# Gated linear recurrence on 64-token chunks, folded in pairs onto the partitions

## The edit

Chunks are of 64 tokens, ten of them; the two chunks of a pair (`cc`) go to the two partition halves of the score tiles. So level 64 is gone, six levels are left, and a score tile is 64 wide. For each level ScalarE builds one key tile `HG_KM` of forward keys in one half and backward keys in the other half of each span, and `mixed` reads the queries of both directions in one moving pattern, so that one product serves both directions. A level is one step over all chunks with one semaphore count, into alternating groups of four PSUM banks. The recurrence runs over ten chunk states a direction, with the final context state taken in on the way. In the output stage the score part and the state part lie in different PSUM banks, and VectorE adds them.

```diff
+HG_KM = 50
-HG_GROUPS = ((0, 3), (3, NT))
+HG_LEVELS, HG_CHUNKS = 6, 2 * NT
...
+        def hg_score(step, c, e, p):
+
+            bank, col = (0, P * c) if c < 4 else (2, 0)
+            return ps[:, 4 * (step % 2) + bank + e, col + 64 * p:col + 64 * p + 64]
...
TensorE:
+                quarters = [(p, e, cc) for p in range(2) for e in range(2) for cc in range(2)]
+                def mixed(r_, p, t0, m):
+                    a = (HG_QB + p) * T + t0
+                    return W[r_, a:a + 2 * (2 * T + m)].rearrange("p (h z) -> p h z", h=2)[:, :, 0:64].rearrange(
+                        "p h (n b) -> p n h b", b=2 * m)[:, :, :, 0:m]
+                for step in range(1 + HG_LEVELS):
+                    pe.wait_ge(S("hg_qk"), at("hg_qk", l, (1, 2)[step] if step < 2 else 2 * step))
+                    if step:
+                        pe.wait_ge(S("hg_km"), at("hg_km", l, step))
+                    if step >= 2:
+                        pe.wait_ge(S("hg_sf"), at("hg_sf", l, step - 1))
                     for c in range(NT):
-                        for h in range(HEADS):
-                            p, e = divmod(h, 2)
-                            r_, cols = slice(64 * e, 64 * e + 64), slice(c * P, (c + 1) * P)
-                            out = ps[:, 2 * (n % 3) + e, p * P:(p + 1) * P]
...
-                                for k_, q_, half in ((HG_KF, HG_QF, 1), (HG_KB, HG_QB, 0)):
-                                    last = mm(near(out, half), slot(k_ + p)[r_, cols], near(slot(q_ + p)[r_, cols], half),
-                                              start=True, stop=True)
-                        last.then_inc(S("hg_s"), 1)
+                        for p, e, cc in quarters:
+                            t0 = c * P + 64 * cc
...
+                                k_, q_ = slot(HG_KM + p)[rows[e], t0:t0 + 64], mixed(rows[e], p, t0, 1 << (step - 1))
+                            last = mm(hg_score(step, c, e, p)[rows[cc]], k_, q_, start=True, stop=True)
+                    last.then_inc(S("hg_s"), 1)
...
+                        for p, e, cc in quarters:
+                            h = 2 * p + e
+                            last = mm(hg_sum(d, 2 * c + cc, slice(64 * p, 64 * p + 64))[rows[e]],
+                                      khtok[rows[cc], c, 64 * h:64 * h + 64], V_[rows[cc], c, 64 * h:64 * h + 64],
                                       start=True, stop=True)
...
+                    bank = 3 * (c % 2)
+                    for p, e, cc in quarters:
+                        h, t0 = 2 * p + e, c * P + 64 * cc
+                        mm(ps[rows[e], bank + cc, 64 * p:64 * p + 64], V_[rows[cc], c, 64 * h:64 * h + 64],
+                           hg_att(c, e, p)[rows[cc]], start=True, stop=True)
                         for d in range(2):
+                            last = mm(ps[rows[e], bank + 2, P * p + 64 * cc:P * p + 64 * cc + 64], state[d][rows[e], 2 * c + cc, p],
+                                      slot((HG_QF, HG_QB)[d] + p)[rows[e], t0:t0 + 64], start=(d == 0), stop=(d == 1))
...
ScalarE:
+                for i in range(HG_LEVELS):
+                    sc.wait_ge(S("hg_qk"), at("hg_qk", l, 1 + 2 * i))
+                    if i:
+                        sc.wait_ge(S("hg_s"), at("hg_s", l, i + 1))
+                    m = 1 << i
+                    halves_of = lambda ap: ap.rearrange("p (n h m) -> p n h m", h=2, m=m)
+                    for d in range(2):
+                        last = copy(halves_of(slot(HG_KM, 2))[:, :, d], halves_of(slot((HG_KF, HG_KB)[d], 2))[:, :, d])
+                    last.then_inc(S("hg_km"), 1)
...
VectorE:
+                def longer(m):
+                    view = lambda ap: ap.rearrange("p (n h m) -> p n h m", h=2, m=m)
+                    whole = lambda d, half: view(decay[d])[:, :, half, 0:1]
+                    wide = lambda d, half: whole(d, half).to_broadcast([P, T // m, m])
+                    for d, k_ in enumerate((kf, kb)):
+                        last = tt(view(k_)[:, :, d], view(k_)[:, :, d], wide(d, 1 - d), ALU.mult)
+                    last.then_inc(S("hg_qk"), 1)
+                    for d, q_ in enumerate((qf, qb)):
+                        last = tt(view(q_)[:, :, 1 - d], view(q_)[:, :, 1 - d], wide(d, d), ALU.mult)
                     last.then_inc(S("hg_qk"), 1)
...
+                for step in range(1 + HG_LEVELS):
+                    ve.wait_ge(S("hg_s"), at("hg_s", l, step + 1))
+                    if step:
+                        longer(1 << (step - 1))
+                    bank = 4 * (step % 2)
+                    for dst, src in ((many, ps[:, bank:bank + 2, 0:512]), (few, ps[:, bank + 2:bank + 4, 0:P])):
...
+                            last = v.copy_predicated(
+                                dst, mask[step - 1].bitcast(U32)[:, None, None, :].to_broadcast(whole_set), src)
+                    last.then_inc(S("hg_sf"), 1)
...
+                    for i in range(HG_CHUNKS - 3):
+                        q = lat + i * nxt
                         for p in range(2):
+                            stt(state[d][:, q + nxt, p], state[d][:, q, p], total(q, p),
+                                hg_sum(d, q, slice(64 * p, 64 * p + 64)), ALU.mult, ALU.add)
...
                 for c in range(NT):
                     ve.wait_ge(S("hg_o"), at("hg_o", l, c + 1))
...
+                    cp(dst, past)
+                    ve.drain()
+                    tt(dst, dst, here, ALU.add).then_inc(S("hg_of"), 1)
```

More of the change, by code:

```diff
@@ L99 @@
 SQUARES = (F0, 24, F0, H0)
-HG_QB, HG_QF, HG_KF, HG_KB, HG_ATT, HG_S = 2, 4, 6, 8, 10, 14
+HG_QB, HG_QF, HG_KF, HG_KB, HG_ATT, HG_S = 2, 4, 6, 8, 10, (12, 14)
+HG_KM = 50
 HG_T, HG_K0, HG_TOK = (40, 42), 44, (50, 52)
-HG_GROUPS = ((0, 3), (3, NT))
+HG_LEVELS, HG_CHUNKS = 6, 2 * NT
 XRAW = 16
@@ L170 @@
     **{n: 2 for n in ("hg_tr", "hg_kt", "hg_u", "hg_fin")},
-    "hg_sig": 4, "hg_qk": 16,
-    **{n: 8 * NT for n in ("hg_s", "hg_sf")},
+    "hg_sig": 4, "hg_qk": 2 + 2 * HG_LEVELS, "hg_km": HG_LEVELS,
+    **{n: 1 + HG_LEVELS for n in ("hg_s", "hg_sf")},
     **{n: NT for n in ("hg_o", "hg_of")},
@@ L349, in level, with hg_att, hg_sum @@
             return C(C_LEV + (13 - n) * P + 64 * (1 - d), RW_CHUNK)
+        def hg_att(c, e, p):
+            x_ = 8 * e + 2 * c + p if c < 4 else 16 + 2 * e + p
+            return slot(HG_ATT, 2)[:, 64 * x_:64 * x_ + 64]
+        def hg_score(step, c, e, p):
+            bank, col = (0, P * c) if c < 4 else (2, 0)
+            return ps[:, 4 * (step % 2) + bank + e, col + 64 * p:col + 64 * p + 64]
+        def hg_sum(d, q, cols=slice(0, P)):
+            c, cc = divmod(q, 2)
+            bank, col = (((0, 7), (1, 2))[d], P * c) if c < 4 else (((4, 5), (3, 6))[d], 0)
+            return ps[:, bank[cc], col + cols.start:col + cols.stop]
         def over(mask, n):
@@ L621, in hgrn @@
                 V_ = slot(PJ_HV, 2).rearrange("p (c v) -> p c v", c=NT)
[L622 to L625, removed]
-                    for c in range(NT):
[L627 to L635, removed]
-                        for h in range(HEADS):
-                            p, e = divmod(h, 2)
-                            r_, cols = slice(64 * e, 64 * e + 64), slice(c * P, (c + 1) * P)
-                            out = ps[:, 2 * (n % 3) + e, p * P:(p + 1) * P]
@@ new lines, in hgrn @@
+                state = [slot(HG_S[d], 2).rearrange("p (q s v) -> p q s v", q=HG_CHUNKS, s=2) for d in range(2)]
+                rows = [slice(64 * e, 64 * e + 64) for e in range(2)]
+                quarters = [(p, e, cc) for p in range(2) for e in range(2) for cc in range(2)]
[3 more added lines that the diff above has]
+                        "p h (n b) -> p n h b", b=2 * m)[:, :, :, 0:m]
@@ L640, in hgrn @@
                             if step == 0:
-                                last = mm(out, slot(HG_K0 + p)[r_, cols], slot(PJ_Q + p)[r_, cols], start=True, stop=True)
+                                k_, q_ = (slot(a + p)[rows[e], t0:t0 + 64] for a in (HG_K0, PJ_Q))
                             else:
-                                near = lambda ap, half: ap.rearrange("p (n h m) -> p n h m", h=2, m=m)[:, :, half, :]
-                                for k_, q_, half in ((HG_KF, HG_QF, 1), (HG_KB, HG_QB, 0)):
-                                    last = mm(near(out, half), slot(k_ + p)[r_, cols], near(slot(q_ + p)[r_, cols], half),
-                                              start=True, stop=True)
@@ L647, in hgrn @@
-                        last.then_inc(S("hg_s"), 1)
-                pe.wait_ge(S("hg_qk"), at("hg_qk", l, 16))
-                pe.wait_ge(S("hg_sf"), at("hg_sf", l, 8 * NT))
+                                k_, q_ = slot(HG_KM + p)[rows[e], t0:t0 + 64], mixed(rows[e], p, t0, 1 << (step - 1))
+                            last = mm(hg_score(step, c, e, p)[rows[cc]], k_, q_, start=True, stop=True)
+                    last.then_inc(S("hg_s"), 1)
+                pe.wait_ge(S("hg_qk"), at("hg_qk", l, 2 + 2 * HG_LEVELS))
```

(64 more changed lines are left out.)

## The program it belongs to

```python
def hgrn_chunk_scan(q, k, v, logf, s0):
    '''Chunkwise S_t = diag(f_t) S_{t-1} + k_t v_t^T, o_t = S_t^T q_t.'''
    ...
    def step(S, inp):
        qc, kc, vc, gc = inp
        b = jnp.cumsum(gc, axis=2)
        o_inter = jnp.einsum('bhtk,bhkv->bhtv', qc * jnp.exp(b), S)
        rel = jnp.exp(jnp.where(causal, b[:, :, :, None, :] - b[:, :, None, :, :], -jnp.inf))
        att = jnp.einsum('bhtk,bhsk,bhtsk->bhts', qc, kc, rel)
        o = o_inter + jnp.einsum('bhts,bhsv->bhtv', att, vc)
        b_end = b[:, :, -1, :]
        S = jnp.exp(b_end)[..., None] * S + jnp.einsum('bhsk,bhsv->bhkv', kc * jnp.exp(b_end[:, :, None, :] - b), vc)
        return S, o
    s_fin, o = lax.scan(step, s0, (chunks(q), chunks(k), chunks(v), chunks(logf)))
...
def hgrn_mixer(p, lb, gnorm_w, s0):
    ...
    for d, fx in enumerate((f_fwd, f_bwd)):
        logf = jnp.logaddexp(jnp.log(lb[d]), jnp.log1p(-lb[d]) + jax.nn.log_sigmoid(fx))
        k = -jnp.expm1(logf)
        ...
        o, s_fin = hgrn_chunk_scan(*seqs, s0[:, d].astype(jnp.float32))
    o = outs[0] + outs[1]
    o = o * lax.rsqrt(jnp.mean(o * o, axis=-1, keepdims=True) + EPS)
    o = o.reshape(B, L, HG_VW) * gnorm_w * jax.nn.silu(g)
```

## Where the time went without the edit

| | before |
|---|---|
| median of 3 runs | 3250.05 us (3249.52 to 3253.13) |
| profiled execution, its own time | 3250.48 us |
| profiled execution, span | 3248.8 us |
| mean granted TensorE clock | 0.867 |
| TensorE matmul busy | 2728.0 us (84%) |
| VectorE busy | 1630.4 us (50%) |
| ScalarE busy | 1089.9 us (34%) |
| share of the chain that ended last | TensorE 77%, VectorE 12%, ScalarE 5% |
| score products (L645), two layers | 1120 records, 120.1 us |

### Its profile

The page is one execution under the profiler, slowest core; times in us unless marked ns, Lnnn a source line. Parts: engine busy times, 40 slices in busy tenths (PEclk is TensorE's granted clock), DMA queues, the critical chain, the costliest instruction groups (busy, mean ns, idle before and its releaser), DMA issues.

```text
span 3248.8 us, 52537 instructions
## 1 busy us (share of the span) xinstructions
PE 2728.0 (84%) x23151; PEld 2360.0 (73%) x23151; DVE 1630.4 (50%) x2119; ACT 1089.9 (34%) x1323; POOL 42.1 (1%) x44
## 2 busy tenths in 40 slices
PE   7879898957678799999879898938678399999995
PEld 5669885846568699977669875837668278888884
DVE  6642364456643422200242454465553378888885
ACT  6641102531112311100131102521112367777773
POOL 0000000000000100000000000000000100000001
PEclk9889857977778899999989757967779699999997
DMA  8922100000002322211112100000000389999994
GB/s 327 370 90 78 53 1 3 1 1 3 2 10 76 140 74 77 71 62 63 52 40 72 46 1 3 1 0 3 2 4 1 120 354 395 399 395 400 391 389 177
DMA packets 63107, 385.54 MB, mean 119 GB/s; under 512 B 6640, under 2 KB 12720, under 8 KB 21808
## 3 DMA queue, kind: packets, MB, share of 16 engines
q1 hardware_dynamic: 53296, 343.95, 27.5%
q0 software_dynamic: 5328, 19.40, 1.6%
q10 hardware_dynamic: 4272, 19.06, 1.5%
HBM read 356.01 MB, written 26.38 MB: 118 GB/s over the span
## 4 chain that ended last, share of the span: by engine, by line
PE 77%; DVE 12%; ACT 5%; DMA 2%; DVEq 2%; issue 1%; POOL 0%; ACTq 0%; SPq 0%; POOLq 0%
PE ps L500 16%; PE ps L1086 12%; PE ps L504 8%; PE ps L1013 6%; PE ps L1090 6%; PE ps L645 3%; PE ps L741 2%; PE ps L752 2%; ACT hi_r L1154 1%; PE ps L854 1%; DVE raw_r L1560 1%; PE ps L852 1%; PE ps L563 1%; PE ps L553 1%; PE ps L840 1%
## 5 line engine op out<-in xcount | busy, mean ns | idle before, releaser
L500 PE MATMUL ps<-work_r,work_r 128*128 128x320 f32 x3328 | 519.5, 314 | 85.0 <-DVE work_r L1586 85.0
L500 PEld LDWEIGHTS ps<-work_r,work_r 128*128 128x128 f32 x3328 | 500.8, 192 | 86.9 <-ACT work_r L1154 44.3
L1154 ACT ACTIVATE work<-ps 128x256 f32<-128x256 f32 (+9 forms) x479 | 199.9, 454 | 985.5 <-PE ps L865 180.1
L1086 PE MATMUL ps<-hi_r,sw_r 128*128 128x512 f32 x1632 | 397.6, 397 | 18.2 <-ACT hi_r L1154 11.3
L1086 PEld LDWEIGHTS ps<-hi_r,sw_r 128*128 128x128 f32 x1632 | 309.4, 191 | 82.9 <-issue 18.9
L1154 ACT ACTIVATE hi_r<-ring 128x2048 fp32r<-128x2048 f32 x152 | 284.5, 1906 | 80.1 <-PE ps L1090 62.0
L504 PE MATMUL ps<-work_r,work_r 128*128 128x320 f32 x1664 | 260.9, 309 | 0.0
L2070 DVE TENSOR_TENSOR raw_r<-ring,hi_r 128x2048 fp32r<-128x2048 f32 x104 | 233.6, 2288 | 38.3 <-ACT hi_r L1154 38.3
L504 PEld LDWEIGHTS ps<-work_r,work_r 128*128 128x128 f32 x1664 | 248.3, 188 | 0.0
L2070 DVE TENSOR_TENSOR raw_r<-work,hi_r 128x2048 fp32r<-128x2048 f32 x100 | 224.7, 2288 | 35.9 <-ACT hi_r L1154 35.9
L1154 ACT ACTIVATE work_r<-ring 128x1024 fp32r<-128x1024 f32 x108 | 113.5, 1055 | 297.6 <-PE ps L504 272.6
(11 more groups left out here) (321 smaller groups left out, 3687.4 us busy)
## 6 DMA issues: line engine op xcount, KB each, us to landing
ring<-stream_d SPq DMA_DIRECT2D x217, 1024.0 KB, 6.1
work<-stream_d SPq DMA_DIRECT2D x100, 1024.0 KB, 8.2
moe_x<-work POOLq DMA_DIRECT2D x17, 512.0 KB, 5.6
work<-moe_x SPq DMA_DIRECT2D x17, 512.0 KB, 10.2
moe_y<-work ACTq DMA_DIRECT2D x17, 512.0 KB, 8.0
sw<-sw_d ACTq DMA_DIRECT2D x2, 2336.0 KB, 10.2
x<-x_in ACTq DMA_DIRECT2D x1, 2560.0 KB, 10.7
y<-x SPq DMA_DIRECT2D x5, 512.0 KB, 3.5
```

The lines of the kernel that those rows point to most:

```text
L500: mm(out, stat(hi, k), mov(x_, k, i), start=(k == 0 and x_ == 0), stop=False)
L1086: mm(ps[:, bank, :], a[:, k * P:(k + 1) * P], moving(w_, k), start=(k == 0 and a is hi), stop=False)
L1154: return act(dst, src, ACT.Copy)
```

## Measured

The kernel now needs 2.9% less time.

The kernel takes 3155.8 us (median of 4 runs, 3152.38 to 3157.99) against 3249.97 us before on the same chip: 0.9706 of the time, 95% interval 0.9692 to 0.9719, 94 us less. The profiled execution took 3157.99 us, at a mean granted clock of 0.878.

The account below looks back on a forecast made before the run. TensorE was taken to set the pace. Per layer, 16 us saved, some 4 and 6 given back, 3 returned by the tail and 3 by the output stage: net 12, 24 in all, so 3226 us, range 3196 to 3254.

Parts of the forecast that it names:

- the mechanism for the scores: Score levels: 80 records a level with 64 weight columns on four alternating quarters, six levels for seven, saving 16 us a layer.
- The output stage: Output stage: twice the records with half the columns, mostly on one quarter after another, 28.5 us against 31.6, 3 less.
- The clock: Score levels: granted clock 0.50 where the change acts; records were estimated at this slow clock.
- A score record: Score levels: pitch read as that of the weight columns, so 53 ns at 64 columns, 4.3 us a level.
- six levels and their waits: Score levels: 6 x 4.3 + 5 x 3.3 = 42 us a layer, against 56.45.
- The waits: Between score levels: four VectorE multiplies of 640 elements, 0.8 us each, 3.3 us with the key copies beside them.
- The ten chunk states: State recurrence: seven state steps a direction for three, at twice 276 ns and a drain each, some 6 us given back.
- the earlier first level: Before the score levels: the step ahead no longer gates the first level, about 2 us saved.
- the shorter tail: After the last score level: its shorter tail returns 3 us.
- The doubled update records: State updates: twice the update records, some 4 us given back.
- its slower rival: Score levels: quarters do not overlap, records stay at 107 ns, a level costs 8.6 + 3.3 us, kernel 3275 us; slower 0.15.

## Review

### Why the prediction was wrong

The direction was right and so, in the main, was the mechanism for the scores, but 24 us were forecast and 94 came; the predicted 3226 us and its range down to 3196 lie above the measured 3155.8. The main cause of the result is that all products of the scores and of the output stage now use one quarter of TensorE's array each (64 rows by 64 columns): score products in turn on different quarters overlap, and in the output stage no product over 128 rows comes between. Where the score products were kept as they are after the change but issued ten in a row on one quarter, the kernel took 3215.31 us, 59 us more; where only the output stage of the old kernel was brought to 64-row products, it took 3204.79 us, 49 us less than the old kernel beside it. Times per record below count two records for each product.

1. **The output stage was put at 28.5 us a layer against 31.6; it took 10.05 and 11.2. This is the step that failed most, some 18 us a layer.** The forecast carried the old pitch over, on the thought that most products still follow one another on one quarter. They do (7 of 12 follow one on their own quarter), but it overlooked what that pitch was made of. At one and the same clock the new stage needs less than half the time: two heads take 1.40 us at 0.50 where one took 1.66, and 0.81 us at 1.00 where one took 0.94. Before, each head had a product over 128 rows, then two over 64. A passage between the two kinds costs 0.23 us at a clock of 0.50, with the overlap lost to it (tiny extra products over 128 rows made a stage 18.7 us longer than equal ones over 64 rows, for 80 passages). The old stage had 40 a layer: 9.2 us of its 31.6, as an estimate from that figure. The Trainium skill, TensorEngine Tiling (Array Packing), Key Properties, says that changing the tiling mode, not just the tile, drains TensorE; that passages cost time here agrees with it, 0.23 us each at most for the drain alone, on average at a clock of 0.50.
2. **The sum in one PSUM place, which the change also takes apart, was not the cause.** With the state products in a bank of their own and nothing else changed the old kernel took 3251.56 us, ratio 0.9997 (0.9985 to 1.001).
3. **The clock was taken as 0.50 for good.** In the old output stage it was 1.00 (2.4 GHz) for the first 1.9 us and about 0.50 (1.2 GHz) for the rest; with 64-row products throughout it was 1.00 for all of the 8.45 us. At 1.00 the old stage took 0.94 us a head, so about 19 us for 20 heads (an estimate); of the 23 us that the 64-row products saved, some 13 are then clock and 10 passages and overlap. After the real change the first layer's stage ran at 0.50 for 3.5 us and at 0.99 for 6.5; at 0.50 throughout it would have taken about 14 us (an estimate, ten times 1.40), so of the 18 us that the forecast missed some 14 are the products and 4 the clock.
4. **A score record was put at 53 ns; it took 30.** The forecast read the old 107 ns as the pitch of 128 weight columns and halved it for 64. The clock stayed at 0.50 as assumed, but the number of weight columns does not set the pitch by itself, and 53 ns supposed that the 64-column loads follow one another. With the order alone changed, at the same clock, a record took 96 ns on one quarter, 52 ns with one half alternating and 30 ns with both. So six levels and their waits took 31.6 us and not 42, 10 us a layer. The Trainium skill, TensorEngine Tiling (Array Packing), Key Properties, states that different tiles can load weights and multiply in parallel; the 96, 52 and 30 ns agree. The old 128-column products gained nothing by turns between row halves, so there the runs do not bear it out.
5. **Neither fewer products nor turns between row halves would have done it alone.** One product for both directions and one level less, on one quarter at a time, cost 62 us a layer, more than the old 56.45. The old products, 128 columns wide, with the row halves taking turns, stayed at 56.37 us and 3252.56 us. Quarters in turn without one product for both directions were not run.
6. **The waits were sized right, with one term left out.** Four multiplies of 640 elements were put at 0.8 us each and took 0.82; with them a level waits 3.1 us (forecast 3.3). With products this short VectorE's other work, taking the scores and shortening the decays, also shows: in three of the six levels VectorE alone sets the pace, up to 6.2 us a level, which costs some 1.4 us a layer (31.65 us against 6 x 2.45 + 5 x 3.1). The ten chunk states cost 5.5 us more a layer (forecast 6), the earlier first level saved 2.3 (2), the shorter tail 2.6 (3). The doubled update records were to cost 4 us; 160 took 2.85 us where 80 had taken 3.08; they lie on alternating quarters, and the granted clock was also higher (0.89 against 0.81), which no run parts. By the forecast's own terms its slower rival, score records at 107 ns, comes to some 3277 us and not 3275.

The account closes: per layer 24.9 us from the levels, 20.4 from the output stage, 4.9 from the start and the tail, less 5.0 for the states, makes 45.2, and the second layer's stage is 45 us shorter (the first 46.8); two layers give 91.8 of the 92.4 us between the spans. Left open is why the clock differs between the variants of the output stage; the runs show that it does, not what decides it.

### What to carry to other kernels

When products use half the rows or half the columns of the array, write a stage so that all of them have the same tile shape and successive ones fall on different quarters: here the order of the score products was worth 59 us, and 64-row products throughout the output stage 49 us, with a third more records and in part through the clock. A pitch read from the old kernel carries over only when it is known what it is made of, so compare records of other shapes and orders at the same granted clock before scaling it. A pipeline may be given up for a strict chain of levels when the work between the waits shrinks by more than the waits cost (8.5 us a level became 2.45 and 3.1).

### What the runs showed of the hardware that was not expected

- With 64-column score products, alternating column halves and alternating row halves were worth the same: 4.17 us a level each, against 7.68 with neither and 2.41 with both, at a clock of 0.50. With 128-column products alternating row halves was worth nothing (56.37 against 56.45 us for the levels).
- TensorE was busy without a gap for 56.45 us in the old score levels, and the granted clock stayed at 0.50 throughout; with 64-row products in the old kernel's output stage it stayed at 1.00 for 8.45 us.
- A product of only two moving columns is not cheap among 64-row products: 80 such records took a stage to 22.86 us. At a clock of 0.50 the stage without them would take about 14 us (an estimate, 240 records at the 58 ns, 1.40 us for 24, at which the changed kernel's stage goes at 0.50), so some 110 ns each.
